# A last chunk kept for the turn in two feed-forward blocks, and three steps set elsewhere in the order

## What was changed

Four things are reordered; no product, cast or copy is added or taken out.

- The last two down units of both feed-forward blocks are no longer run one after the other. Chunks 0 to 2 of both units come first, then the first half of the turn, then chunk 3 of both units. `unit_done` for both is counted behind the turn.
- In `enter_dve` (behind both output projections and the first feed-forward block) the third residual chunk is added behind the low parts of the first half of the turn instead of ahead of them.
- At the start of the hybrid layer the row of the norm's root is made two quarters of a unit earlier, in the middle of the third unit.
- In the first lap of the second attention (g = 0) the next group's queries are multiplied by their tables behind the probabilities of the second pair, not ahead of them.

```diff
@@ lap_dve
                 self.max_dve(g, PAIRS[1])
                 self.probs_dve(g, PAIRS[0])
-                if g < GROUPS - 1:
+                if 0 < g < GROUPS - 1:
                     self.rot_parts_dve(g + 1, "q", (g + 1) % 2)
                 self.probs_dve(g, PAIRS[1])
+                if g == 0:
+                    self.rot_parts_dve(1, "q", 1)
                 if g < GROUPS - 1:
                     self.rot_sum_dve(g + 1, "q")
@@ enter_dve
             if split_between:
                 lo()
+            turn_dve(h0, targets[:1], HALVES[0], turned_in)
             residual_dve(banks, marked, last, 2)
-            turn_dve(h0, targets[:1], HALVES[0], turned_in)
             residual_dve(banks, marked, last, 3)
             turn_dve(h0, targets[:1], HALVES[1], turned_in)
@@ Ffn
-            def down_pe(self, j, turn_between=None):
-                u, (gh, gl) = self.down(j), self.gate(j)
-                last = j == F_LAPS - 1
+            def product(self, j, k, t, n):
+                gh, gl = self.gate(j)
+                wh, wl = parts_of(self.down(j), 2)
+                tk, nn = slice(t * P, (t + 1) * P), slice(n * 512, (n + 1) * 512)
+                return three(bank[ACC[t][n]][:, :], gh[:, k, tk], gl[:, k, tk], wh[:, k, nn], wl[:, k, nn],
+                             j == 0 and k == 0, j == F_LAPS - 1 and k == 1, skip_group_check=True)
+
+            def down_pe(self, j):
                 T.wait_ge(g_lo, self.l0 + j + 1)
...
-                for c, (t, n) in enumerate(CHUNKS):
-                    product(0, t, n)
-                    mm = product(1, t, n)
-                    if c < 3:
-                        mm.then_inc(chunk_mm, 1)
-                    else:
-                        mm.then_inc(unit_done, 1)
-                    if c == 2:
-                        turn_between()
...
+            def last_down_pe(self, turn_between):
+
+                laps = (F_LAPS - 2, F_LAPS - 1)
+                for j in laps:
+                    T.wait_ge(g_lo, self.l0 + j + 1)
+                    T.wait_ge(lo_done, self.down(j) + 1)
+                    for t, n in CHUNKS[:3]:
+                        for k in range(2):
+                            mm = self.product(j, k, t, n)
+                        if j == laps[1]:
+                            mm.then_inc(chunk_mm, 1)
+                turn_between()
+                for j in laps:
+                    for k in range(2):
+                        mm = self.product(j, k, *CHUNKS[3])
+                    mm.then_inc(unit_done, 1)
@@ Ffn.pe
-                self.down_pe(F_LAPS - 2)
-                self.down_pe(F_LAPS - 1, after)
+                self.last_down_pe(after)
@@ delta_first_pe
             for step in range(4):
+                if step == 2:
+                    row_pe(7, 5, R0)
                 tokens(unit_d(2, 2), 2, step, raw_x)
-            row_pe(7, 5, R0)
```

More of the change, by code:

```diff
@@ L1129, in up_pe @@
                         features(self.up(j, s), self.up_bank(j, s), step)
-            def down_pe(self, j, turn_between=None):
-                u, (gh, gl) = self.down(j), self.gate(j)
-                last = j == F_LAPS - 1
-                T.wait_ge(g_lo, self.l0 + j + 1)
[L1135 to L1142, removed]
+            def product(self, j, k, t, n):
[4 more added lines that the diff above has]
+                             j == 0 and k == 0, j == F_LAPS - 1 and k == 1, skip_group_check=True)
@@ new lines, in down_pe @@
+            def down_pe(self, j):
+                T.wait_ge(g_lo, self.l0 + j + 1)
+                T.wait_ge(lo_done, self.down(j) + 1)
+                for k in range(2):
+                    for t, n in CHUNKS:
+                        mm = self.product(j, k, t, n)
[4 more added lines that the diff above has]
+                    T.wait_ge(g_lo, self.l0 + j + 1)
+                    T.wait_ge(lo_done, self.down(j) + 1)
+                    for t, n in CHUNKS[:3]:
+                        for k in range(2):
+                            mm = self.product(j, k, t, n)
+                        if j == laps[1]:
+                            mm.then_inc(chunk_mm, 1)
+                turn_between()
+                for j in laps:
@@ L1143, in down_pe @@
                     for k in range(2):
-                        for t, n in CHUNKS:
-                            mm = product(k, t, n)
+                        mm = self.product(j, k, *CHUNKS[3])
                     mm.then_inc(unit_done, 1)
-                    return
-                for c, (t, n) in enumerate(CHUNKS):
-                    product(0, t, n)
-                    mm = product(1, t, n)
-                    if c < 3:
-                        mm.then_inc(chunk_mm, 1)
-                    else:
-                        mm.then_inc(unit_done, 1)
-                    if c == 2:
-                        turn_between()
```

## What the kernel has to compute

```python
def conv_ffn(h, w_up, conv_w, conv_b, w_down):
    u = h @ w_up
    up = jnp.pad(u, ((0, 0), (CONV_W - 1, 0), (0, 0)))
    u = conv_b + sum(conv_w[j] * up[:, j:j + S_] for j in range(CONV_W))
    gate, val = jnp.split(u, 2, axis=-1)
    return (jax.nn.silu(gate) * val) @ w_down
...
    for l in range(DEPTH):
        if l < N_A:
...
            o = moba_attention(to_bhsd(q), to_bhsd(k), to_bhsd(heads(v, N_HEADS)))
        else:
...
            o = swa_sink_attention(to_bhsd(q), shared_k, shared_v, sinks_b[i])
        x = x + o.transpose(0, 2, 1, 3).reshape(B_, S_, N_HEADS * HEAD_DIM) @ w_o
        x = x + conv_ffn(rmsnorm(x, ffn_norm[l]), w_up[l], conv_w[l], conv_b[l], w_down[l])
    return rmsnorm(x, final_norm)
...
def hybrid_layer(x, n_mix_pre, ...):
    xn = rmsnorm_2(x, n_mix_pre)
    proj = xn @ w_in
```

## Baseline

| what | value |
|---|---|
| time, median of 3 runs (lowest, highest) | 1375.13 us (1374.88, 1375.97) |
| the profiled execution's own time | 1376.55 us |
| its span in the trace | 1375.0 us |
| mean granted TensorE clock | 0.994 of full speed |
| TensorE matmuls busy | 1341.9 us, 98% |
| VectorE, ScalarE, GpSimd busy | 915.9, 713.8, 87.4 us (67%, 52%, 6%) |
| chain that ended last | TensorE 90%, VectorE 5%, DMA 2%, ScalarE 2%, issue 1% |
| HBM traffic | 158 GB/s over the span |
| TensorE idle before line 314 behind the first output projection (126.82 us) | 0.26 us |

### Profiler output for the unedited kernel

The page is one execution under the profiler, slowest core; times in us unless marked ns, Lnnn a source line. Parts: engine busy times, 40 slices in busy tenths (PEclk is TensorE's granted clock), DMA queues, the critical chain, the costliest instruction groups (busy, mean ns, idle before and its releaser), DMA issues.

```text
span 1375.0 us, 24197 instructions
## 1 busy us (share of the span) xinstructions
PE 1341.9 (98%) x10030; PEld 1203.4 (88%) x10030; DVE 915.9 (67%) x1458; ACT 713.8 (52%) x1206; POOL 87.4 (6%) x178
## 2 busy tenths in 40 slices
PE   9999999999999999999999999999999999899996
PEld 8888999999789999898999988878988887789895
DVE  7875887787869877767666677654566654655552
ACT  6645665555756555476555555453334443544441
POOL 1000000000000000012221222200000000000000
PEclk9999999999999999999999999999999999999999
DMA  8443565553245655533332322246543553455530
GB/s 317 152 158 127 180 219 191 193 190 139 82 150 183 216 184 184 210 112 125 124 108 108 112 105 93 98 179 219 187 161 137 186 184 143 182 196 184 184 123 31
DMA packets 33484, 218.38 MB, mean 159 GB/s; under 512 B 4064, under 2 KB 5600, under 8 KB 7904
## 3 DMA queue, kind: packets, MB, share of 16 engines
q1 hardware_dynamic: 29488, 210.78, 42.8%
q10 hardware_dynamic: 3888, 6.07, 1.3%
HBM read 215.78 MB, written 1.05 MB: 158 GB/s over the span
## 4 chain that ended last, share of the span: by engine, by line
PE 90%; DVE 5%; DMA 2%; ACT 2%; issue 1%; POOL 0%; SPq 0%; ACTq 0%; DVEq 0%; POOLq 0%
PE bank L314 27%; PE bank L316 25%; PE bank L315 25%; PE bank L1689 1%; PE bank L1705 1%; DMA sb_conv<-conv 1%; DMA sb_raw<-stream 1%; PE bank L701 1%; PE bank L752 1%; PE bank L426 1%; DVE sb_w_lo L295 1%; PE bank L773 1%; PE bank L1709 1%; PE bank L1546 1%; DVE sb_w_lo L278 0%
## 5 line engine op out<-in xcount | busy, mean ns | idle before, releaser
L314 PE MATMUL bank<-sb_h_hi,sb_w_hi 128*128 128x256 f32 x1536 | 443.2, 289 | 2.3 <-DVE sb_h_lo L462 2.0
L315 PE MATMUL bank<-sb_h_lo,sb_w_hi 128*128 128x256 f32 x1536 | 430.0, 280 | 0.0
L316 PE MATMUL bank<-sb_h_hi,sb_w_lo 128*128 128x256 f32 x1536 | 429.8, 280 | 0.0
L314 PEld LDWEIGHTS bank<-sb_h_hi,sb_w_hi 128*128 128x128 f32 x1536 | 289.6, 189 | 11.2 <-issue 7.3
L276 DVE TENSOR_TENSOR sb_w_lo<-sb_raw,sb_w_hi 128x1024 fp32r<-128x1024 f32 x182 | 222.1, 1220 | 111.7 <-ACT sb_w_hi L268 111.2
L315 PEld LDWEIGHTS bank<-sb_h_lo,sb_w_hi 128*128 128x128 f32 x1536 | 289.3, 188 | 2.6 <-issue 1.4
L316 PEld LDWEIGHTS bank<-sb_h_hi,sb_w_lo 128*128 128x128 f32 x1536 | 289.9, 189 | 0.0
L268 ACT CAST sb_w_hi<-sb_raw 128x1024 fp32r<-128x1024 f32 x188 | 197.0, 1048 | 86.9 <-PE bank L316 85.7
L278 DVE TENSOR_TENSOR sb_w_lo<-sb_raw,sb_w_hi 128x1024 fp32r<-128x1024 f32 x182 | 222.1, 1220 | 0.0
L269 ACT CAST sb_w_hi<-sb_raw 128x1024 fp32r<-128x1024 f32 x188 | 197.6, 1051 | 0.0
L314 PE MATMUL bank<-sb_w_hi,sb_h_hi 128*128 128x256 f32 (+1 forms) x480 | 152.9, 318 | 2.0 <-DVE sb_h_lo L460 1.4
(11 more groups left out here) (355 smaller groups left out, 2009.6 us busy)
## 6 DMA issues: line engine op xcount, KB each, us to landing
sb_raw<-stream SPq DMA_DIRECT2D x199, 1024.0 KB, 4.8
sb_row<-rows ACTq DMA_DIRECT2D x3, 512.0 KB, 3.5
sb_x<-x SPq DMA_DIRECT2D x2, 512.0 KB, 5.3
sb_raw<-stream SPq DMA_DIRECT2D x2, 512.0 KB, 6.6
sb_norm_b<-norm_b ACTq DMA_DIRECT2D x4, 256.0 KB, 3.4
out<-sb_x ACTq DMA_DIRECT2D x4, 256.0 KB, 2.0
sb_retain<-retain ACTq DMA_DIRECT2D x1, 768.0 KB, 4.1
sb_masks<-mask_full ACTq DMA_DIRECT2D x1, 192.0 KB, 6.2
```

The lines of the kernel that those rows point to most:

```text
L314: T.matmul(out_ap, l_hi, r_hi, start=start, stop=False, **kw)
L315: T.matmul(out_ap, l_hi, r_lo, start=False, stop=False, **kw)
L316: return T.matmul(out_ap, l_lo, r_hi, start=False, stop=stop, **kw)
```

## Forecast, written ahead of the run

TensorE, busy 98% of the span, was taken as the bound, so closed gaps count: 0.5 + 0.55 + 0.8 + 0.5 + 0.9 = 3.25 us (0.24%), giving 1371.9 us, range 1370.3 to 1373.8.

## Measured

Run time stayed within half a per cent, down by 0.27%.

The changed kernel takes 1371.84 us (median of 8 runs, 1370.57 to 1373.14) against 1375.75 us (8 runs, 1373.74 to 1376.47) for the kernel before: ratio 0.9973, 95% interval 0.9962 to 0.9984, 3.9 us less. The profiled execution took 1371.99 us, with a span of 1370.5 us. The number of instructions is the same, 24197, and TensorE's busy time too (1341.4 us after, 1341.9 before): what went was waiting.

A forecast was written before the change was run, and what follows sets the result against it.

The forecast's parts named there:

- The turns of the feed-forward blocks: Behind both feed-forward turns, 12 matmuls (2.8 us) instead of 6 outlast the 2.0 us to the low parts: 0.5 + 0.55 us.
- The output projections: Behind both output projections, VectorE starts the low parts 0.7 us sooner with the residual behind them: 0.4 + 0.4 us.
- The attention: Second attention's first lap: second pair's probabilities start at 347.8 instead of 348.3, queries still just in time: 0.5 us back.
- The hybrid layer's row: Hybrid layer's start: the row two quarters earlier, 24 matmuls or 2.8 us, removes TensorE's wait: 0.9 us.
- six terms: Predicted gains: feed-forward turns 0.5 and 0.55, output projections 0.4 and 0.4, second attention 0.5, hybrid layer's row 0.9 us.
- The slower case: Both feed-forward ends: next-layer casts wait for a weight slot freed some 5 us later; TensorE loses about 3 us each, 1378; slower 0.04.

## Looking back

### Why the prediction was right, and where it was too small

**The main cause.** TensorE bounds the kernel (98% busy), and the change closed five gaps in its stream and shortened a sixth. At a turn, where TensorE transposes x between two stages, the gap is the wait for the low parts that VectorE writes of the transposed x. The six are: two behind the turns of the feed-forward blocks, two behind the turns of the output projections, one ahead of the hybrid layer's gates, and two thirds of the wait in the second attention, of which 0.28 us are left of 0.80. Between the same matmuls TensorE took 0.58, 0.62, 0.51, 0.52, 1.09 and 0.55 us less, together 3.87 us, and the medians went from 1375.75 to 1371.84 us. With one of the four parts put back at a time, these stretches went back to within 0.02 us of the old values for the chunk, the residual and the queries and 0.08 us for the row, and no other of the six moved by more than 0.02 us: in the traces the parts add up and don't help or hinder each other. Everything behind a closed gap simply came earlier; the other 1283 us of the trace, the two clock steps below aside, differ by 0.03 us in all.

**The turns of the feed-forward blocks.** Said: 12 matmuls instead of 6 behind the turn last longer than the low parts take, worth 0.5 and 0.55 us. The trace has 0.58 and 0.62, and with the old order of chunks alone the idle times were 0.33 and 0.38 us again. The mechanism was right. The size was off by the start of the stream: after a wait the first matmul of 128x256 is followed by the next only 0.19 us later (315.56 to 315.75 before the change), within a stream after 0.12 (314.70 to 314.82 after it). The prediction corrected the row's idle time for the modelled end of the last matmul, 0.16 us, but not for these 0.07 us. What makes the first step slower was not tried; it is not the wait alone, since behind the norm row's small matmuls, with no wait, the first step of the changed kernel is 0.20 us as well (600.94 to 601.14).

The Trainium skill's page "TensorE: Matmul & The Clock Gate", part 2 (What happens when you issue a matmul), says that back-to-back matmuls hide the draining of one behind the filling of the next, which an isolated one can't. The trace agrees in kind, with 0.72 us between the starts around a wait of 0.33 us and 0.23 us without one.

**The output projections.** Said: 0.4 and 0.4, since VectorE begins 0.7 us sooner when it does not add the third residual chunk first. Measured 0.51 and 0.52. Of the missing 0.11 and 0.12 us, 0.08 are the same slower first step (0.20 instead of 0.12 us at 399.36), and 0.02 were rounded off. The 0.7 us was misread: it is the length of the residual's own instruction, but ahead of that VectorE had also stood idle for the third chunk's matmuls, 0.72 us at the second projection and 4.38 at the first. Counted from the turn, the low parts began 1.4 us sooner at the second (1.72 us instead of 3.09) and 2.8 us sooner at the first (1.72 instead of 4.49). The gaps, some 0.5 us, would have closed with either. The helper that was changed also serves the first feed-forward block, where the prediction counted nothing and gave no reason. That came true: with the residual put back that end stayed at 18.15 us, as VectorE waits there for ScalarE's high parts, 0.84 us even when it adds the residual first.

**The attention.** Said: of a wait of 0.80 us only 0.5 come back, as the exponentials end too late for more, and the later queries are just in time. Measured 0.55: counted from the first pair's transposes on TensorE, the probabilities begin 0.95 us behind instead of 1.52. On TensorE 0.28 us of wait are left, VectorE idles 0.55 us for ScalarE, and the queries come 0.13 us before the scores that need them, where 0.25 had been worked out.

**The hybrid layer's row.** Said: the 0.9 us gap closes, since VectorE had been idle and the row comes 2.8 us earlier. Measured 1.09. The gap was gone already with the row moved by half as much, 1.04 us. The gap itself had the size that was forecast: 1.04 us from start to start (611.78 to 612.82) where the stream takes 0.11, so 0.92. Of the rest, about 0.11 us is a small change of TensorE's own pace: matmuls of 128x256 start 118 ns apart ahead of the row and 113 ns apart from half a microsecond behind it, before and after alike, and 24 more of them now run at 113. With half the way 12 fewer did, and the stretch was 0.06 us longer. Another 0.08 us is not the row's: it stayed away when the row alone was put back (14.75 us for the stretch against 14.83 before the change). What sets the two paces was not tried.

**The sum.** Forecast 3.25 us, the six stretches 3.87, the medians 3.9 (interval 2.2 to 5.2). Each of the six terms was 0.05 to 0.2 us too small, all in the same direction. That the time still fell on the forecast, 1371.84 us for 1371.9, is owed in part to the kernel before, which took 1375.75 us beside the changed one and 1375.13 us in the runs that the forecast started from.

**The slower case did not come.** It needed the casts for the next layer to wait for the slot that the second-to-last down unit frees later. In the changed kernel the first cast behind either block (at 322.67 and 590.69 us) follows ScalarE's own instruction before it with no idle time, as it did before the change (323.62 and 593.27), so it waited for no slot.

**The clock.** The profiles differ by 4.48 us, the medians by 3.9. Behind a 2.29 us wait of TensorE in the delta rule's first inverse the granted clock fell from the higher level (2.4 GHz) to the lower (1.2 GHz) for 3.4 us in the profile of before, which cost 1.20 us, and not in that of after; at the mixer's output the slow stretch was longer after, 0.62 us. With the row alone put back the drop appeared (1.0 us), with the chunk alone put back it appeared too although the row stood early, and in three other kernels with an early row (the residual put back, the queries put back, the row moved by half as much) it did not. It is thus no sure effect of the change, and the six stretches agree with the medians without it. Whether the change makes such drops rarer stays open. The medians with the chunk, the row, the residual or the queries put back, 1373.26, 1373.74, 1373.34 and 1372.47 us, have intervals of about 0.1% to either side, too wide to say. With the row put back 8 of 10 runs had a mean granted clock of 0.992, the lowest seen, against 2 of 8 of the changed kernel; but of the kernel before, where the row is as late, only 6 of 31 had it.

The Trainium skill's page "TensorE: Matmul & The Clock Gate", part 1 (The HAM clock gate), says that the number of slow matmuls at a kernel's start varies between runs of the same kernel, with the phase of the clock gate. No run here shows that, as each of the seven profiles is of another kernel. That the same 2.29 us wait came with a drop in three of them and not in four could have a like reason, which is not shown.

### What to carry to other kernels

Where one engine is 98% busy, look for the single idle times of a fraction of a microsecond in its timeline, and for each see what work independent of the awaited result could stand in it, or what the awaiting engine does first that nobody needs yet. Count a gap from the start of the last instruction to the start of the next against the stream's pace, with the slower first step after it, not by the idle time that the row states: here 0.33 us of stated idle were worth 0.58. Effects of 0.5 us in 1370 are below what a few runs can time, but two traces laid against each other, from one same instruction to another, show them to some hundredths.

### What was not expected of the hardware

The idle time stated in TensorE's row understated the loss by 0.25 us on average at the four turns (0.33, 0.38, 0.26 and 0.26 us against 0.58, 0.62, 0.51 and 0.52). Matmuls of 128x256 with new weights each ran at two steady paces at the same granted clock, 118 and 113 ns, and went from the first to the second about half a microsecond behind the small matmuls that make the norm's row, in each of the three places where these were put. DMA traffic alone does not set the pace: from 131.5 to 135.5 us and from 607 to 611 us of the kernel before its share was 0.00, with 118 ns in the first stretch and 113 in the second. The cause stays open.
